# Gather split in two, and the small expert's halves added by a product with a shift matrix

### What does this kernel compute?

```python
D_MODEL, SEQ, D_FF, N_EXPERTS, TOP_K = 1024, 256, 3584, 8, 2

def swiglu(h, w_gate, w_up, w_down):
    a = jnp.einsum('bsd,df->bsf', h, w_gate)
    b = jnp.einsum('bsd,df->bsf', h, w_up)
    return jnp.einsum('bsf,fd->bsd', jax.nn.silu(a) * b, w_down)

def moe_swiglu(h, router, w_gate, w_up, w_down):
    logits = jnp.einsum('bsd,de->bse', h, router).astype(jnp.float32)
    vals, idx = lax.top_k(logits, TOP_K)
    gates = jax.nn.softmax(vals, axis=-1)
    combine = jnp.sum(jax.nn.one_hot(idx, N_EXPERTS, dtype=jnp.float32) * gates[..., None], axis=-2)
    y = jnp.zeros_like(h)
    for e in range(N_EXPERTS):
        y = y + combine[..., e:e + 1].astype(h.dtype) * swiglu(h, w_gate[e], w_up[e], w_down[e])
    return y
```

### What does the change do?

The small expert's lower sums are copied out of PSUM and added to the upper ones in place, by one product of 512 columns with a shift matrix (`lower`) for each of up and gate; before, both banks were copied out, one turned by four transposes and its halves added by a reduction on VectorE, the other turned and added by products with a matrix of two identities. The activation is now computed unturned at 64 useful rows and turned by four transposes (`small_turn`), placed after the first two units of the next step, or between the last two large units at the pair's end. The gather's hi and lo rows come from two products of 192 columns each, of the hi and the lo part of the tokens, so that ScalarE's copies alone bring them into SBUF and VectorE's subtractions go. The gather is spread over the last units of the pair; its rows share a buffer with fixed places (`xx`), and so do the picks.

```diff
@@ -231,11 +232,10 @@
...
-            pick = sb("pick", [P, TILES, 2, P], F32R, scope=glu)
-            small_h = sb("small_h", [P, 2, FT * HALF], scope=glu)
...
-            both_halves = sb("both_halves", [P, HALF], scope=glu)
+            lower = sb("lower", [P, HALF], F32R, scope=glu)
+            low_sums = sb("low_sums", [P, FCH], F32R, scope=glu)
...
@@ -311,7 +310,8 @@
...
-        B_X, B_PUT, B_GATE, B_SC, B_SC_LAST = (0, 1, 2, 3), 4, 5, (4, 5, 6, 7), (0, 1, 2, 3)
+        B_X, B_X_FIRST = (0, 1, 2, 3, 0, 1, 2, 3), (0, 1, 2, 3, 4, 5, 6, 7)
+        B_PUT, B_GATE, B_SC, B_SC_LAST = 4, 5, (4, 5, 6, 7), (0, 1, 2, 3)
...
@@ -362,32 +362,24 @@
...
-        def two(bank):
-            return ps[:, bank, :].rearrange("p (k t) -> p k t", k=2)
+        GX = 2 * P + 2 * HALF
+        gathered = free(xx[:, 0, 0, 0:1], (GX, KT), (1, GX))
+        LARGE_HI, LARGE_LO = slice(0, P), slice(P + 2 * HALF, GX)
+        SMALL_HI, SMALL_BOTH = slice(P, P + HALF), slice(P, P + 2 * HALF)
+
+        pick = free(xx[:, 1, KT // 2, 0:1], (P + 3 * HALF, TILES), (1, P + 3 * HALF))
+
+        def picks_of(t, odd):
+
+            return pick[:, t, HALF:HALF + P] if odd == 0 else pick[:, t, HALF + P:3 * HALF + P]
...
@@ -783,12 +775,11 @@
...
-            def gather_hi(pair):
-
-                for b in range(4):
-                    act.wait_ge(gx_done, 4 * pair + b + 1)
-                    act.activation(xhi[:, 2 * b:2 * b + 2, 0:P + HALF], two(B_X[b])[:, :, 0:P + HALF], ACT.Copy)\
-                        .then_inc(gxhi, 1)
+            def gather_out(pair, n, banks=B_X):
+
+                act.wait_ge(gx_done, 4 * pair + n + 1)
+                b = banks[2 * n]
+                act.activation(gathered[:, 2 * n:2 * n + 2, :], ps[:, b:b + 2, 0:GX], ACT.Copy).then_inc(gx_out, 1)
...
@@ -813,29 +804,35 @@
...
-            def sums_of(part, unit):
+            def low_sums_of(part, unit):
 
                 act.wait_ge(units_done, unit)
-                act.activation(small_sums(part), four((B_UB, B_GB)[part]), ACT.Copy).then_inc(sums_out, 1)
+                act.activation(low_sums[:, :], ps[:, (B_UB, B_GB)[part], :], ACT.Copy).then_inc(low_out, 1)
 
             def small_silu(pair, s):
 
                 act.wait_ge(folded, STEPS * pair + s + 1)
-                act.activation(small_h[:, 0, :], small_folded(1), ACT.Silu).then_inc(silu_b, 1)
+                act.activation(silu[:, 1, :], ps[:, B_GB, :], ACT.Silu).then_inc(silu_b, 1)
 
             def small_thi(pair, s):
 
-                act.wait_ge(act_b, STEPS * pair + s + 1)
-                act.activation(small_t(0), small_act(), ACT.Copy).then_inc(thi_b, 1)
+                act.wait_ge(turned_b, STEPS * pair + s + 1)
+                act.activation(small_t(0), small_turned(), ACT.Copy).then_inc(thi_b, 1)
+
+            def next_rows(pair):
+
+                for n in range(1, 3):
+                    gather_out(pair + 1, n)
+                act.wait_ge(units_done, pair_unit(pair, PAIR_UNITS - 3))
+                for b in range(2):
+                    y_hi(0, b)
+                gather_out(pair + 1, 3)
...
@@ -847,43 +844,42 @@
...
-                sums_of(0, pair_unit(pair, 5))
+                low_sums_of(0, pair_unit(pair, 5))
                 cut(MOE0 + 9, r)
-                sums_of(1, pair_unit(pair, 7))
+                low_sums_of(1, pair_unit(pair, 7))
                 put_out(pair)
+                small_silu(pair, 0)
...
                     unit = pair_unit(pair, 12 * s - 4)
-                    cut(c + 2, rs)
-                    small_silu(pair, s - 1)
-                    for i in range(3, 5):
+                    for i in range(2, 6):
                         cut(c + i, rs)
                     small_thi(pair, s - 1)
-                    for i in range(5, 7):
-                        cut(c + i, rs)
-                    sums_of(0, unit + 3)
+                    cut(c + 6, rs)
+                    low_sums_of(0, unit + 3)
                     for i in range(7, 9):
                         cut(c + i, rs)
                     large_silu(pair, s, unit + 5)
                     for i in range(9, 11):
                         cut(c + i, rs)
-                    sums_of(1, unit + 7)
+                    low_sums_of(1, unit + 7)
                     for i in range(11, 13):
                         cut(c + i, rs)
                     large_thi(pair, s)
                     cut(c + 13, rs)
+                    small_silu(pair, s)
                 cut(MOE0 + PAIR_UNITS - 2, r)
-                small_silu(pair, STEPS - 1)
                 if final:
                     small_thi(pair, STEPS - 1)
-                    cut(MOE0 + PAIR_UNITS - 1, r)
-                else:
-                    cut(MOE0 + PAIR_UNITS - 1, r)
+                cut(MOE0 + PAIR_UNITS - 1, r)
+                if not final:
                     small_thi(pair, STEPS - 1)
+                    gather_out(pair + 1, 0)
                     cut(MOE0 + PAIR_UNITS, r)
-                    gather_hi(pair + 1)
-
-            gather_hi(0)
+                    next_rows(pair)
...
@@ -1320,9 +1316,10 @@
...
-                dve.tensor_scalar(pick[:, t, 0, :], iota1, pos[:, t, col(0)], None, ALU.is_equal).then_inc(pick_ready, 1)
-                dve.tensor_scalar(pick[:, t, 1, :].rearrange("p (r s) -> p r s", r=2), free(iota1[:, 0:1], (0, 2), (1, HALF)),
+                dve.tensor_scalar(pick[:, t, 0:HALF], iota1[:, 0:HALF], pos[:, t, col(1)], None, ALU.is_equal)
+                dve.tensor_scalar(picks_of(t, 1).rearrange("p (r s) -> p r s", r=2), free(iota1[:, 0:1], (0, 2), (1, HALF)),
                                   pos[:, t, col(1)], None, ALU.is_equal).then_inc(pick_ready, 1)
+                dve.tensor_scalar(picks_of(t, 0), iota1, pos[:, t, col(0)], None, ALU.is_equal).then_inc(pick_ready, 1)
...
@@ -1365,14 +1362,6 @@
...
-            def gather_lo(pair):
-                for b in range(4):
-                    dve.wait_ge(gxhi, 4 * pair + b + 1)
-                    k = slice(2 * b, 2 * b + 2)
-                    dve.tensor_tensor(xlo[:, k, 0:P], two(B_X[b])[:, :, 0:P], xhi[:, k, 0:P].bitcast(F32), ALU.subtract)
-                    dve.tensor_tensor(xhi[:, k, P + HALF:2 * P], two(B_X[b])[:, :, P + HALF:2 * P],
-                                      xhi[:, k, P:P + HALF].bitcast(F32), ALU.subtract).then_inc(gxlo, 1)
...
@@ -1401,22 +1390,16 @@
...
-            def small_up(pair, s):
-
-                dve.wait_ge(up_turned, STEPS * pair + s + 1)
-                dve.tensor_reduce(small_act(), turned_both(B_UB), mybir.AxisListType.X, ALU.add).then_inc(up_added, 1)
-
             def small_mul(pair, s):
 
                 dve.wait_ge(silu_b, STEPS * pair + s + 1)
-                dve.wait_ge(up_added, STEPS * pair + s + 1)
-                dve.tensor_tensor(small_h[:, 1, :], small_h[:, 1, :], small_h[:, 0, :], ALU.mult)\
+                dve.tensor_tensor(act_h[:, 1, :], ps[:, B_UB, :], silu[:, 1, :], ALU.mult)\
                     .then_inc(act_b, 1)
 
             def small_tlo(pair, s):
 
                 dve.wait_ge(thi_b, STEPS * pair + s + 1)
-                dve.tensor_tensor(small_t(1), small_act(), small_t(0).bitcast(F32), ALU.subtract).then_inc(tlo_b, 1)
+                dve.tensor_tensor(small_t(1), small_turned(), small_t(0).bitcast(F32), ALU.subtract).then_inc(tlo_b, 1)
...
@@ -1441,13 +1424,11 @@
...
-                    small_up(pair, s - 1)
-                    cut(c + 2, rs)
                     small_mul(pair, s - 1)
-                    for i in range(3, 5):
+                    for i in range(2, 6):
                         cut(c + i, rs)
                     small_tlo(pair, s - 1)
-                    for i in range(5, 9):
+                    for i in range(6, 9):
                         cut(c + i, rs)
...
@@ -1457,23 +1438,14 @@
...
-                small_up(pair, STEPS - 1)
-                if final:
-                    small_mul(pair, STEPS - 1)
-                    cut(MOE0 + PAIR_UNITS - 2, r)
-                    small_tlo(pair, STEPS - 1)
-                    cut(MOE0 + PAIR_UNITS - 1, r)
-                else:
-                    cut(MOE0 + PAIR_UNITS - 2, r)
-                    small_mul(pair, STEPS - 1)
-                    cut(MOE0 + PAIR_UNITS - 1, r)
-                    small_tlo(pair, STEPS - 1)
+                small_mul(pair, STEPS - 1)
+                cut(MOE0 + PAIR_UNITS - 2, r)
+                small_tlo(pair, STEPS - 1)
+                cut(MOE0 + PAIR_UNITS - 1, r)
+                if not final:
                     cut(MOE0 + PAIR_UNITS, r)
-                    gather_lo(pair + 1)
...
@@ -1850,31 +1822,29 @@
...
-            def gather(pair, first=False):
+            def gather(pair, kts, banks=B_X):
 
                 pe.wait_ge(pick_ready, 4 * pair + 4)
-                for kt in range(KT):
-                    dst = ps[:, B_X[kt // 2], kt % 2 * SEQ:(kt % 2 + 1) * SEQ]
```

(141 more changed lines are left out.)

2 lines of the change are left out of this document (removed).

### Where does the old version spend its time?

The page is one execution under the profiler, slowest core; times in us unless marked ns, Lnnn a source line. Parts: engine busy times, 40 slices in busy tenths (PEclk is TensorE's granted clock), DMA queues, the critical chain, the costliest instruction groups (busy, mean ns, idle before and its releaser), DMA issues.

```text
span 1353.1 us, 18809 instructions
## 1 busy us (share of the span) xinstructions
PE 1333.0 (99%) x6459; PEld 1066.6 (79%) x6459; DVE 1129.3 (83%) x1000; ACT 966.2 (71%) x904; POOL 13.7 (1%) x26
## 2 busy tenths in 40 slices
PE   9999999999999999999999999999999999999997
PEld 7788888888787777777777777777777778777775
DVE  6585644444556789999999999999999999999998
ACT  6555433344455478888887888888888887888886
POOL 1100000000000000000000000000000000000000
PEclk9999999999999989999999999999999999999999
DMA  9823655555461069999999999999999999999994
GB/s 374 319 73 141 217 186 186 186 186 186 142 226 36 18 250 395 421 422 422 422 402 364 418 422 421 422 422 368 410 422 422 422 421 399 381 421 422 422 422 194
DMA packets 61402, 433.26 MB, mean 320 GB/s; under 512 B 7067, under 2 KB 7242, under 8 KB 10033
## 3 DMA queue, kind: packets, MB, share of 16 engines
q1 hardware_dynamic: 59312, 426.80, 78.6%
q0 software_dynamic: 1888, 5.78, 1.3%
q10 hardware_dynamic: 160, 0.14, 0.0%
HBM read 431.60 MB, written 1.09 MB: 320 GB/s over the span
## 4 chain that ended last, share of the span: by engine, by line
PE 88%; DVE 5%; ACT 2%; DMA 2%; issue 2%; DVEq 0%; ACTq 0%; SPq 0%
PE ps L1506 19%; PE ps L1508 19%; PE ps L1507 19%; PE ps L1926 6%; PE ps L1925 6%; PE ps L1940 3%; PE ps L1941 3%; DVE wlo L930 3%; PE ps L1971 2%; DMA raw<-in_moe_down 2%; PE ps L1859 1%; PE ps L1630 1%; PE ps L1657 1%; PE ps L1967 1%; PE ps L1979 1%
## 5 line engine op out<-in xcount | busy, mean ns | idle before, releaser
L930 DVE TENSOR_TENSOR wlo<-raw,whi 128x2048 fp32r<-128x2048 f32 (+1 forms) x403 | 908.0, 2282 | 101.0 <-PE ps L1508 64.1
L552 ACT ACTIVATE whi<-raw 128x2048 fp32r<-128x2048 f32 (+1 forms) x403 | 765.4, 1916 | 117.3 <-PE ps L1508 46.3
L1506 PE MATMUL ps<-whi,xhi 128*128 128x512 f32 (+1 forms) x880 | 346.9, 394 | 5.2 <-DVE wlo L930 2.6
L1508 PE MATMUL ps<-whi,xlo 128*128 128x512 f32 (+1 forms) x880 | 342.1, 389 | 0.0
L1507 PE MATMUL ps<-wlo,xhi 128*128 128x512 f32 (+1 forms) x880 | 342.1, 389 | 0.0
L1506 PEld LDWEIGHTS ps<-whi,xhi 128*128 128x128 f32 x880 | 165.3, 188 | 44.9 <-DVE wlo L930 6.7
L1508 PEld LDWEIGHTS ps<-whi,xlo 128*128 128x128 f32 x880 | 165.2, 188 | 34.3
L1507 PEld LDWEIGHTS ps<-wlo,xhi 128*128 128x128 f32 x880 | 165.3, 188 | 32.5
L1926 PE MATMUL ps<-wlo,xhi 128*64 128x512 f32 x392 | 155.2, 396 | 0.0
L1925 PE MATMUL ps<-whi,xhi 128*128 128x512 f32 x392 | 153.6, 392 | 0.0
L1506 PE MATMUL ps<-whi,thi 128*128 128x512 f32 x320 | 126.5, 395 | 0.3 <-DVE wlo L930 0.2
(11 more groups left out here) (251 smaller groups left out, 1074.1 us busy)
## 6 DMA issues: line engine op xcount, KB each, us to landing
raw<-in_moe_up SPq DMA_DIRECT2D x112, 1024.0 KB, 9.2
raw<-in_moe_gate SPq DMA_DIRECT2D x112, 1024.0 KB, 9.7
raw<-in_moe_down SPq DMA_DIRECT2D x112, 1024.0 KB, 9.6
raw<-in_ffn_up SPq DMA_DIRECT2D x14, 1024.0 KB, 4.8
raw<-in_ffn_gate SPq DMA_DIRECT2D x14, 1024.0 KB, 4.8
raw<-in_ffn_down SPq DMA_DIRECT2D x14, 1024.0 KB, 4.8
raw<-in_dil_w_in SPq DMA_DIRECT2D x10, 1024.0 KB, 4.8
raw<-in_swa_w_in SPq DMA_DIRECT2D x4, 1024.0 KB, 19.3
```

Of the source, the lines that this page charges most:

```text
L552: act.activation(whi[:, c % HIS, 0:span(c)], raw[:, c % RAW, 0:span(c)], ACT.Copy).then_inc(hi_ready, 1)
L930: dve.tensor_tensor(wlo[:, c % LOS, 0:n], raw[:, c % RAW, 0:n], whi[:, c % HIS, 0:n].bitcast(F32), ALU.subtract).then_inc(lo_ready, 1)
L1506: pe.matmul(dst, ahi, bhi, start=start, stop=False)
L1508: return pe.matmul(dst, alo, bhi, start=False, stop=stop)
```

### What were the times without the change?

| | us |
|---|---|
| time, median of 3 runs (1353.07 to 1354.71) | 1353.39 |
| time of the profiled execution | 1354.99 |
| its span | 1353.1 |
| TensorE matmul busy in the span | 1333.0 (99%) |
| VectorE busy | 1129.3 (83%) |
| ScalarE busy | 966.2 (71%) |
| TensorE clock granted, mean | 0.996 |

### What did the forecast say?

TensorE had no gap worth naming, but loads near 422 GB/s capped its 15 us saving at 8 us: some 2.2 at each of three boundaries, 1.5 at the start, nearly nothing in load-paced steps; 1345.5 us, range 1338 to 1356.

### What happened to the run time?

The kernel needs nearly the same time, 0.27% more.

The changed kernel takes 1357.37 us (median of 20 runs), the kernel before 1353.99 us (20 runs on the same chip): 1.0027 times as long, with a 95% interval of 1.0020 to 1.0033. So it is 3.4 us slower by the medians and 3.7 us by the ratio, though TensorE's matmuls are down from 6459 to 6289. Its profiled execution has a span of 1357.4 us against 1353.1.

A forecast was written before the change was run, and what follows sets the result against it.

The forecast's parts named there:

- TensorE would save 0.44 us a step: Each step: old fold of 0.44 + 0.84 us plus 0.06 restart replaced by 0.90 us; times 28 steps, 12.3 us.
- the 15 us in all: Whole kernel, were TensorE alone the limit: 12.3 us from the steps plus 2.8 us from four gathers.
- the loads pace the later steps: Late in a pair, loads at 421 GB/s set the 29.86 us step; nearly nothing comes back in load-paced steps.
- the gather would take 3.1 us: The gather's 32 products: 3.84 us at 256 columns, 3.1 at 192; 0.7 less for each of four, 2.8 us.
- The named way to a slower kernel: Gather products at four cycles a column: about 10 us each gather, 25 us more, end near 1364 us; chance of slower 0.14.
- 2.2 us would come back at each of three boundaries: Pair boundaries: VectorE loses eight gather subtractions and a reduction per step, buffers come free sooner; some 2.2 us each.
- 1.5 us would come at the start: At the start, 1.5 us was expected back, as part of the 8 us in all.

### Why was the prediction wrong?

The main cause: the change makes ScalarE round the second weight unit of each new pair later, because the last gathered rows now come late and stand ahead of that rounding in its program. VectorE's subtraction is late with it by 0.85, 0.92 and 0.55 us at the three boundaries, counted from the old pair's 79th of 84 units, the weight buffers come free later, and the loads, which land every 2.487 us from there on and pace the rest of the pair, never make up for it: the gaps in the stream of loads behind the three boundaries grew from 15.5 to 20.0 us. With that one unit rounded and subtracted ahead of the other boundary work, and all else of the change kept, the kernel took 1353.5 us, as the kernel before it (ratio 1.0000), where the change as made took 1357.4. And in the kernel before, two unused copies on ScalarE at the same place, 1.04 us at each of three boundaries, cost 3.1 us (1.9 to 4.5).

- **That TensorE would save 0.44 us a step** was right. With each load cut to half its bytes a step took 28.82 us in the changed kernel and 29.24 in the old one. But the 15 us in all that this was to be worth "were TensorE alone the limit" were too many: with halved loads the changed kernel was 8.5 us faster than the old one. The gather saved less than forecast, and TensorE stood idle 0.90, 0.54 and 0.53 us for the late subtraction at the boundaries; the rest is open.
- **That the loads pace the later steps, and the saving there buys nearly nothing,** was right too. Late steps take 29.8 us in the changed kernel, as in the one before; the changed kernel only comes to that pace sooner, while the one before still took 29.25 us a step in the middle of its third and fourth pair. With another 6.7 us of TensorE's work left out (the shift products cut to 8 columns) the time stayed at 1358.0 us. The Trainium skill, page "HBM Reference", section "Specifications (TRN2)", says that a core streaming alone measures about 425 GB/s, bounded by its DMA engines. The trace agrees: 422 GB/s, and no slice above 423.
- **That the gather would take 3.1 us** instead of 3.84 gave only half of the saving: 28 of its products took 0.87 + 1.32 + 0.88 = 3.07 us, 0.11 us each, so all 32 take 3.5, and four gathers save 1.4 us and not 2.8. The named way to a slower kernel, products of 192 columns that stream much slower than those of 256 and an end near 1364 us (its own terms, 1353.4 + 25 - 12.3, make 1366), isn't what happened: at 0.11 us such a product isn't slower than one of 256 (0.12 us), only not three quarters of it. The kernel is slower for another reason.
- **That 2.2 us would come back at each of three boundaries** was the step that failed. It rested on VectorE being busy 30.00 of 30 us after the boundary: with eight subtractions less, it was to free buffers sooner. VectorE did get the time, and spent it waiting: 2.96 us at the first boundary for ScalarE's rounding, where before it waited 0.29 us. The time between the same subtraction (of the 79th of a pair's 84 units) in two consecutive pairs, instead of falling by 2.2 us, grew by 1.2, 1.6 and 1.7 us, 4.5 in all. What had to be looked at was not how much work each engine has there, but what stands in ScalarE's program ahead of the next rounding. Before, the gather was done in one piece before the old pair's last two units, so its last rows were out of PSUM at 699.8 us. Split, its last quarter comes behind one of these units and waits for PSUM banks to be emptied besides. ScalarE was ready for its copy at 700.2, stood 0.74 us idle for it, and started the rounding at 701.95 instead of 701.39, in a trace that had been 0.30 us ahead at the 79th unit.
- **That 1.5 us would come at the start** can't be judged. The first pair, measured from its first subtraction to the 79th, took 218.9 us for 219.9, and in three more kernels with the change and whole loads 216.9 to 218.8. But the kernel before, with nothing added but the two copies at each later boundary, took 217.9 there, so single profiles differ by more than the gain that was forecast.

The sum then is -1.0 us in the first pair, +4.5 in the three periods after it, and +0.7 us by which the profiled execution of the changed kernel was already late before the experts began, in code that the change doesn't touch: 4.2 of the 4.3 us by which the two spans differ. The medians differ by 3.4.

Not all of the 4.5 us is settled. The late second unit makes 0.85 + 0.92 + 0.55 = 2.3 us of it. Another 0.4 us at each boundary, 1.2 in all, comes at the eleventh unit, where the small expert's silu of the first step now stands ahead of a rounding. Putting the rounding first there brought 0.2 us in the trace at the first boundary, since VectorE then waited for the silu, and the time, 1356.6 us, can't be told from the changed kernel's. About 1 us is left, at the second and third boundary, and its cause stays open. With the two unused copies in the kernel before, the same measure grew by 4.3 us for 3.2 us of delay, so the rest need not come from another part of the change. Rounding this unit first gave back 3.7 us of the changed kernel, but it was not tried in the kernel before; so how much of that undoes the delay, and how much is a gain of its own, is not shown.

### What carries over to other kernels?

When TensorE is 99% busy, look whether the loads run at their ceiling too: here cutting the loads to half their bytes gave 2.6 us alone (1353.85 to 1351.24 us), the change alone cost 3.4, and both together gave 11.1 us (to 1342.71), so either limit hid the other. In a kernel paced by loads, price a change by when it frees the buffers that loads wait for. For that, read each engine's program in order at the places where the load rate dips, and ask what now stands ahead of the instruction that frees them; work taken off an engine helps only if the engine was what that instruction waited for.

### What did the runs show of the hardware that was not expected?

Products of 128x192 in fp32r start 0.11 us apart, those of 128x256 0.12 us and those of 128x512 0.23 us. One cut from 512 to 8 columns took 0.12 us less of TensorE, which leaves 0.11 us as well: of the widths seen here, nothing below 256 columns was faster than 0.11 us. Transposes of 128x128, four in 0.44 us, are at 0.11 us too.

A load of 1 MB issued in the full stream lands some 10 us later, and one issued in the gaps behind the first boundary of the changed kernel 4.8 to 8 us later; in the dense layer it is 4.8 us, and with loads of 0.5 MB, the DMA engines 62% busy, 3.5 to 3.9 us. All of these are longer than the 2.49 us that a unit costs in the stream. From 4.8 and 2.49 us I estimate that at least two loads have to be in flight at all times to keep the pace, and the kernel before shows that two aren't always enough: the load issued at 721.09 us, with two others in flight and the next one issued 2.2 us behind it, landed 7.60 us later, 4.9 us after the load ahead of it. That would explain why a buffer freed late at the boundary is lost time although there are six of them. No run varied the number in flight.
